# Seven modulation chunks moved from the first merge to the first projections

## The edit

Of the 25 chunks that were left to the merge, 18 stay: every sixth step of the branch products has one (six in all) where every third had one (13), and the 12 chunks in the output projection stay where they are. The first projections take 59 chunks in place of 52, in about three of four blocks; the spacing of all follows from `MODS_AT`. The order of the chunks is the same. The seven that move, numbers 52 to 58, have one product each.

```diff
-MERGE_MODS = 25
-MERGE_MODS_AT = [6 + 3 * n for n in range(13)] + [48 + n for n in range(12)]
+MERGE_MODS = 18
+MERGE_MODS_AT = [6 + 6 * n for n in range(6)] + [48 + n for n in range(12)]
 MERGE_LOADS_AT = [0, 1] + [n + 1 for n in MERGE_MODS_AT[:-2]]
 MODS_AT = {n * 77 // (77 - MERGE_MODS): n for n in range(77 - MERGE_MODS)}
```

## The computation

```python
silu_c = jax.nn.silu(c)
silu_cc = jax.nn.silu(c_ctx)
mod = (silu_c @ w_mod[i] + b_mod[i])[:, None, :]     # w_mod: 2048 x 12288
sh1, sc1, g1, sh2, sc2, g2 = jnp.split(mod, 6, axis=-1)
mod_c = silu_cc @ w_mod[i] + b_mod[i]                # shift and scale of the first norm are used
```

```python
merged = (mg[:, :, 0] * (y_a @ w_branch[l, 0])
          + mg[:, :, 1] * (y_b @ w_branch[l, 1])
          + mg[:, :, 2] * (y_c @ w_branch[l, 2]))
h = h + merged @ w_out[l]
```

## The kernel as it stood

| | before |
|---|---|
| median of 3 runs | 4483.15 us (4483.1 to 4487.58) |
| the profiled execution | 4486.27 us, span 4484.4 us |
| TensorE busy | 4219.9 us, 94% of the span |
| VectorE busy | 3004.4 us, 67% |
| ScalarE busy | 2015.3 us, 45% |
| HBM read | 737.20 MB, 170 GB/s over the span |

### Its profile

How to read it: one execution, slowest core, us unless ns; L and a number is a source line. 1 busy time by engine, 2 the same in 40 slices (tenths; PEclk the granted TensorE clock), 3 DMA queues, 4 the chain that set the end, 5 groups by cost and what they waited for, 6 DMA issues and landing times.

```text
span 4484.4 us, 66741 instructions
## 1 busy us (share of the span) xinstructions
PE 4219.9 (94%) x27552; PEld 3763.6 (84%) x27552; DVE 3004.4 (67%) x4776; ACT 2015.3 (45%) x3194; POOL 0.2 (0%) x4
## 2 busy tenths in 40 slices
PE   7999889999999998879998999998999999999998
PEld 7999867998988885668886998988788888888887
DVE  7888754676777654457776455688776767676766
ACT  4444464443452243344443434256454545555554
POOL 0000000000000000000000000000000000000000
PEclk9999999999999999989998999999999999999999
DMA  7888433367755441200002554434555454545452
GB/s 281 320 314 310 171 132 123 128 235 266 273 189 190 165 161 61 91 10 1 1 1 76 161 206 151 172 111 199 195 192 227 176 231 176 228 181 218 189 210 94
DMA packets 136927, 764.42 MB, mean 170 GB/s; under 512 B 12352, under 2 KB 30016, under 8 KB 67392
## 3 DMA queue, kind: packets, MB, share of 16 engines
q1 hardware_dynamic: 136640, 760.32, 46.4%
HBM read 737.20 MB, written 23.07 MB: 170 GB/s over the span
## 4 chain that ended last, share of the span: by engine, by line
PE 70%; DVE 9%; ACT 3%; DMA 3%; issue 1%; DVEq 0%; SPq 0%; ACTq 0%
PE ps L3403 15%; PE ps L3374 9%; PE ps L917 6%; PE ps L918 6%; PE ps L919 6%; PE ps L3376 5%; PE ps L2742 1%; PE ps L3302 1%; PE ps L2745 1%; PE ps L3294 1%; PE ps L846 1%; PE ps L847 1%; PE ps L848 1%; DMA ring<-w_branch_dram 1%; PE ps L2733 1%
## 5 line engine op out<-in xcount | busy, mean ns | idle before, releaser
L3403 PE MATMUL ps<-pieces,gact_parts 128*128 128x512 f32 x3072 | 710.2, 392 | 13.1 <-DVE pieces L3498 7.4
L3403 PEld LDWEIGHTS ps<-pieces,gact_parts 128*128 128x128 f32 x3072 | 578.6, 189 | 137.0 <-issue 6.6
L3374 PE MATMUL ps<-hp_parts,pieces 128*128 128x512 f32 x1792 | 635.3, 399 | 7.7 <-DVE pieces L3498 7.7
L848 PE MATMUL ps<-x_rounded,ring_rounded 128*128 128x256 f32 x2000 | 560.3, 280 | 0.0
L3376 PE MATMUL ps<-hp_parts,pieces 128*128 128x256 f32 x1792 | 503.8, 281 | 0.0
L3498 DVE TENSOR_TENSOR pieces<-ring,pieces 128x512 fp32r<-128x512 f32 x464 | 320.7, 692 | 272.5 <-ACT pieces L3441 272.1
L3441 ACT ACTIVATE pieces<-ring 128x512 fp32r<-128x512 f32 x464 | 293.1, 632 | 354.2 <-PE ps L3376 264.8
L3441 ACT ACTIVATE pieces<-area 128x512 fp32r<-128x512 f32 x496 | 311.4, 630 | 311.9 <-PE ps L3403 201.1
L3498 DVE TENSOR_TENSOR pieces<-area,pieces 128x512 fp32r<-128x512 f32 x496 | 341.3, 690 | 160.7 <-ACT pieces L3441 152.2
L3374 PEld LDWEIGHTS ps<-hp_parts,pieces 128*128 128x128 f32 x1792 | 337.4, 188 | 91.4 <-issue 7.9
L848 PEld LDWEIGHTS ps<-x_rounded,ring_rounded 128*128 128x128 f32 x2000 | 379.4, 190 | 0.0
(11 more groups left out here) (536 smaller groups left out, 9425.7 us busy)
## 6 DMA issues: line engine op xcount, KB each, us to landing
ring<-u_dram SPq DMA_DIRECT2D x128, 1024.0 KB, 6.5
area<-v_dram SPq DMA_DIRECT2D x124, 1024.0 KB, 8.9
ring<-w_mod_dram SPq DMA_DIRECT2D x96, 1024.0 KB, 7.0
ring<-w_mg_dram SPq DMA_DIRECT2D x80, 1024.0 KB, 4.9
ring<-w_z_dram SPq DMA_DIRECT2D x77, 1024.0 KB, 7.0
ring<-w_branch_dram SPq DMA_DIRECT2D x80, 512.0 KB, 4.0
ring<-w_out_dram SPq DMA_DIRECT2D x32, 1024.0 KB, 5.0
ring<-w_y_dram SPq DMA_DIRECT2D x20, 1024.0 KB, 4.9
```

What stands on the lines that cost most here:

```text
L848: return nc.tensor.matmul(out, rest, hn_rounded[:, k, :], start=False, stop=last)
L3374: both = nc.tensor.matmul(bank(s).rearrange("p (a t) -> p a t", t=T), piece[:, b, 0, k * P:(k + 1) * P], hp2[:, :, c, :], start=(c == 0), ...
L3403: last = nc.tensor.matmul(out, gact[:, k, ga, s, t * P:(t + 1) * P], piece[:, b, va, :], start=(s == 0 and w == 0), stop=(s == GROUP - 1 a ...
```

## A guess before measuring

The prediction took TensorE to bound the first projections and transfers the branch products, down to TensorE's floor. From 4483 us it took 9 us gained and added 3 us lost: 4477 us, range 4465 to 4491.

## On the chip

Slower: a run takes 0.71% more time than it did.

The changed kernel takes 4516.63 us (median of four runs, 4510.12 to 4523.4), the kernel before 4484.26 us beside it: 1.0071 times as long, 95% interval 1.0059 to 1.0082, some 32 us slower.

What follows compares the result with a forecast made beforehand.

Steps and rivals of the forecast that it cites:

- TensorE sets the pace of the projections and VectorE has room: First projections: TensorE busy throughout, 5.63 us a block; VectorE gets 16 us more work against about 60 us idle.
- About 3 us are lost in the projections: First projections: a chunk's load waits for a buffer freed two blocks earlier, next weights queued behind; 3 us lost.
- At worst TensorE stalls 0.3 us a block for 57 blocks, 17 us: First projections: queue delays weights past two blocks of lookahead, 17 us, kernel at 4492 us; chance of slower 0.22.
- The transfers are not the limit of the projections: First projections: unstated assumption, no size given; TensorE was to keep setting the pace with seven more chunks.
- 8 us are gained in the branch products, up to 3 more at the output weights: Branch products lose seven 1 MB transfers and their VectorE products, 8 us; output weights queue behind one transfer fewer, up to 3.
- TensorE's floor: Branch products: matmuls alone need 52.5 and 56.1 us of two 60 us windows, so at most 11 us to gain.

## Looking back

### Why the prediction was wrong

The forecast was 4477 us: 9 us gained in and right behind the branch products, 3 us lost in the first projections. The kernel became 32 us slower. The main cause: in the projections the one load queue stands still until VectorE frees one of the two chunk buffers, and the weights that TensorE needs next are behind it in the same queue. With 59 chunks in place of 52 that wait grew from 169 to 294 us between 60 and 420 us, the weights came late, and the projections ended at 513.4 us in place of 478.7, 34.7 us later. With a third buffer for the chunks, and nothing else of the change altered, they ended at 476.9 us and the kernel took 4479.5 us; with the chunks' loads one place later in the queue, 477.1 and 4479.6 us.

- *TensorE sets the pace of the projections and VectorE has room.* Right as far as it went: the kernel before with the 16 us of additional VectorE products alone took 4485.0 us against 4484.7. But room on VectorE was not what ran short.

- *About 3 us are lost in the projections.* This is the term that was mis-sized; it measured 34.7 us. The mechanism had been named in the prediction (the load waits for a buffer freed only two blocks earlier, the weights are behind it), but its price was taken from VectorE's average load, 5.2 of 5.63 us a block. It had to be taken from the turn, that is, from the end of one chunk on VectorE to the end of the chunk two further on: 0.7 us until the weights behind the chunk's load are issued, 7.0 from there to their rounding, 1.1 until the split begins, 2.3 for two splits and 4.4 for the chunk's two products. In the changed kernel such a turn took 15.5 us, and the turns took 16.3 on average while chunks with two products passed. TensorE needs 2 x 77/59 x 5.63 = 14.7 us for the blocks of two chunks; with 52 chunks it needed 2 x 77/52 x 5.63 = 16.7. So TensorE's time for two chunks went from longer than the turn to shorter. The parts could be read from the trace of before: there the turn from 123.85 us took 15.7 us, 7.2 of them from the issue of the weights to their rounding. The two blocks of lookahead can cover a single delay, but this one came back each time.

- *At worst TensorE stalls 0.3 us a block for 57 blocks, 17 us.* The right rival at little over half its price. By 398 us, when the last chunk with two products was done (the 57th block), TensorE was 264 matmuls behind the kernel before, 31 us or 0.54 us a block; little was lost after that. Its idle time by then was 21.6 us in place of 0.8 (24.2 to 470 us), a little more than the 17. What was missing was the clock: behind four idle gaps of 2.2 to 2.7 us it fell. From 92 to 94 us, for one, TensorE was granted 0.50, 1.2 in place of 2.4 GHz, right behind 2.6 us without work. So the granted clock was 0.97 in four of the seven windows of 60 us from 60 to 480 us, where it had been 1.00 in all; that is some 1.8 us in each, about 7 in all. The remaining 3 to 4 us by 398 us were not told apart.

- *The transfers are not the limit of the projections.* Not said in so many words, but assumed. It holds: with the chunks' loads one place later the DMA engines moved 354 GB/s in one window of 60 us, and TensorE kept its full pace of 509 matmuls there and 511 or 512 in the five windows behind it; the changed kernel moved 284 to 316 in its windows. The Trainium skill, "DMA: Bandwidth & Descriptors", section "Specifications", gives about 358 GB/s of HBM for one core as the limit. No run here shows it as one: 354 GB/s is below it, but a stretch of 10 us in the same trace (60 to 70 us) has 390. What counts here is that 354 is above the 329 that 59 chunks and 77 blocks ask for at TensorE's pace ((1 + 59/77) x 1.0486 MB in 5.63 us).

- *8 us are gained in the branch products, up to 3 more at the output weights.* The second about holds, the first doesn't. The branch products went from 150.3 to 148.0 us, 2.3 us; the step to the output weights from 21.8 to 18.1, 3.7 us. There the last chunk's load stood right before the transfers of the side input, the residual (2 MB) and the output weights, and now stands 21 us ahead of them; the first load of output weights landed in 9.5 us in place of 12.5. The 8 us had been read as the distance to TensorE's floor. But TensorE's waits in the branch products did not shrink with the chunks: 11.2 us with 13 of them and 9.5 with 6. In the chain of work that ended last, both traces have seven waits there for a load of branch weights (0.5 MB, 6 to 8 us to land), most of them 17 to 21 us apart. In both, each of these loads is the one issued right behind a chunk's load: behind nearly every second of them before, behind nearly every one after. So there were as many such waits with half the chunks. That sharing the engines with the chunk makes these loads late was not tried. With the loss in the projections removed, what remains of the change is the -5 to -7 us measured with the third buffer and with the later loads.

The opposite edit bears this out. The kernel before, with its 52 chunks loaded one block earlier and so waiting for a chunk only two blocks back, took 4616 us, 131 us more, with the same bytes and products; the queue then waited 316 us for VectorE and 2 us for TensorE in the same stretch. The Trainium skill, "DMA: Bandwidth & Descriptors", section "Anatomy of one DMA — SWDGE (gpsimd) path", says that DMA engines do not wait on semaphores and that any such wait is held by the issuing sequencer before dispatch. The changed kernel's trace agrees for SyncE's queue: a chunk's load was issued 0.1 us after VectorE's last use of the buffer (120.92 us), and the weights behind it, whose slot had been free, 0.6 us after that.

### What to carry to other kernels

When a queue issues loads in order, a load that waits for a buffer holds up every load behind it; read from the queue's own waits which engine frees its buffers, and how much wait for the pace-setting engine is left (here 139 us of 308 before the change, 2 after). Price a tighter spacing by the turn from a buffer's release to its next release, in the rows of before, and not by the busy share of the engines in it. Where the turn is longer than the spacing, try one more buffer, or the load one place later in the queue; either removed the loss here, and loading one place earlier, in the kernel before, cost 131 us.

### What was not expected of the hardware

Loading earlier cost more than the change itself: 131 us for one block, from the same transfers. The change asked more of the DMA engines and left them less busy: share 0.88 and 316 GB/s at 180 to 240 us before, 0.80 and 298 GB/s after; with the changed kernel's transfers and the chunks' loads one block later it was 0.91 and 338 GB/s at the same place. And the same number of waits for branch weights stood in the chain with 6 chunks as with 13.
